# Seven quarter products for eight in both MLP stages of a decoder step

## The chip, the cores and the metric

The kernel runs on one core of a Trainium2 chip. The metric is the time of one execution on the device in microseconds (us). TensorE multiplies, VectorE, ScalarE and GpSimd do elementwise work (GpSimd reads no PSUM in this kernel), and SyncE (SP) issues most transfers. Each engine takes its own instructions in order; semaphores order the engines among one another.

## What is computed

One decoder step over 2048 prompt tokens and 64 sample tokens of 1024 features: projection, two attentions, output projection, MLP. The change touches the last two:

```
o = concat(oa, ob)
x = x + o @ w_o                       # x: 2112 x 1024, w_o: 1024 x 1024
u = relu(rmsnorm(x, g_mlp) @ w_up)    # w_up: 1024 x 4096
y = x + (u * u) @ w_down              # w_down: 4096 x 1024
```

All in float32. Each float32 operand is split as `hi` (rounded, written by ScalarE) and `lo` (the rest, subtracted by VectorE), and a product is three matmuls: hi*hi, hi*lo, lo*hi.

## The kernel before

`project`, `attend_fox`, `attend_dilated` and `attend_samples` (up to about 1910 us) are the same in both kernels. `finish` treats the tokens in two groups, of 8 and of 9 tiles of 128 tokens (the 17th tile holds the 64 sample tokens); for each group `join_heads` and then `mlp` run.

`join_heads`: `w_o` is loaded and split in 16 pieces, then for each tile TensorE turns the attention output (L2748), multiplies it by `w_o` (L2787 to L2789, 48 matmuls of 512 columns) and turns the normalized row block (L2757). VectorE adds PSUM to the tile of `x1` (L2727), ScalarE squares and scales it (L2664, L2666), GpSimd takes the power of -1/2 (L2683), VectorE multiplies by the gain (L2701), and ScalarE and GpSimd split the result into `h_hi`, `h_lo` (L2645, L2676). The first up-projection of the MLP (L2770 to L2772) is already issued in it. All 8 or 9 tiles of `x1`, `h_hi` and `h_lo` stay in SBUF.

`mlp`: 16 blocks of 256 hidden features (FBLK). SP loads each block of `w_up` and `w_down` in four pieces of 512 KB (L2861) as soon as VectorE has split the piece before it in the same buffer; ScalarE and VectorE split the pieces (L2882, L2964). Tokens go in chunks of up to 512 columns. For a chunk, TensorE does the up-projection into one of two PSUM buffers (L3008 to L3010), ScalarE applies relu (L2889), GpSimd squares (L2948), ScalarE and VectorE split u (L2893, L2971), and TensorE multiplies it by `w_down`, tile by tile, in 12 matmuls of 512 columns (L3031 to L3033). VectorE adds each tile's two halves of PSUM to `x1` in SBUF (L2988). TensorE does the next chunk's up-projection before the present chunk's down-projection, so the u of a chunk has a whole chunk's products as cover. SBUF holds the sums until the last block; only `y` is stored (L2873).

## Time and profile before

| | |
|---|---|
| time, median of 3 runs (lowest, highest) | 3653.38 us (3651.86, 3654.7) |
| span of the profiled execution | 3647.8 us |
| granted TensorE clock, mean over the span | 0.980 |
| TensorE busy | 3465.1 us (95%) |
| VectorE busy | 1491.2 us (41%) |
| ScalarE busy | 1123.8 us (31%) |
| GpSimd busy | 1099.6 us (30%) |

The span runs from the first to the last instruction of the profiled execution; the time of a run is 5.6 us more than the span. Matmuls overlap, so one lasts longer than the step from its start to the next one's. "PEclk" or the granted clock is the share of 2.4 GHz that TensorE was given: 1.0 is 2.4 GHz, 0.5 is 1.2 GHz. In a timeline, what stands in brackets is the idle time before an instruction and who ended it.

### The profile page before, as it was taken

Reading aid. Unit: us, or ns where it says so; the run is one execution under the profiler, and the core shown is the slowest. Engines: PE = TensorE matmul, PEld = TensorE weight load, DVE = VectorE, ACT = ScalarE, POOL = GpSimd, SP = SyncE. Lnnn points to the kernel's source line nnn. Section 1 sums busy time; section 2 is a strip of 40 time slices with the busy share of each in tenths; the row PEclk is TensorE's granted clock in tenths of the full one; section 3 lists DMA queues with packets and bytes.
Section 4 is the critical chain, followed back from the end, with each engine's and each line's share of the span. In section 5 each row is a group of like instructions: output and inputs, shape, how many; then the busy total and the mean of one; then the engine's idle time right before and its main releaser. Section 6 shows DMA issues by size and latency. Waiting matters only on the chain. (4 is left out here: it accounts for less than half of the span.)

```text
span 3647.8 us, 50724 instructions
## 1 busy us (share of the span) xinstructions
PE 3465.1 (95%) x18240; PEld 2687.8 (74%) x18240; DVE 1491.2 (41%) x2874; ACT 1123.8 (31%) x1664; POOL 1099.6 (30%) x1029
## 2 busy tenths in 40 slices
PE   7999999799997999899989999999999999999999
PEld 7987788555554666654437788888877888888888
DVE  2223333466545766243323434333333334343333
ACT  3322223245553667522214311111113211111111
POOL 1223456577775666501331100000101100000000
PEclk9999999899998999899989999999999999999999
DMA  5546667876655677489953211111113111111111
GB/s 194 200 164 205 215 209 217 204 200 195 189 163 149 171 201 208 162 323 331 321 190 135 76 51 46 46 46 46 46 70 136 47 47 46 46 46 46 34 35 64
DMA packets 301228, 503.45 MB, mean 138 GB/s; under 512 B 48594, under 2 KB 190420, under 8 KB 295636
## 3 DMA queue, kind: packets, MB, share of 16 engines
q1 hardware_dynamic: 264052, 366.09, 33.3%
q10 hardware_dynamic: 23032, 80.04, 6.5%
q0 software_dynamic: 13952, 54.80, 4.1%
q8 instruction: 115, 1.88, 0.2%
q14 instruction: 77, 0.63, 0.1%
HBM read 403.98 MB, written 164.50 MB: 156 GB/s over the span
## 5 line engine op out<-in xcount | busy, mean ns | idle before, releaser
L2988 DVE TENSOR_TENSOR fin_x<-mlp_y,fin_x 128x512 f32<-128x512 f32 x544 | 350.2, 686 | 756.4 <-PE mlp_y L3033 756.4
L2948 POOL TENSOR_TENSOR mlp_u<-fox_in_squares 128x1024 f32<-128x1024 f32 (+2 forms) x80 | 132.4, 1655 | 1319.0 <-ACT fox_in_squares L2889 1319.0
L3033 PE MATMUL mlp_y<-fin_w_hi,mlp_u_lo 128*128 128x512 f32 x1088 | 426.2, 392 | 0.0
L681 PE MATMUL proj_z<-proj_w_lo,proj_x_hi 128*128 128x512 f32 (+1 forms) x816 | 304.0, 373 | 0.0
L680 PE MATMUL proj_z<-proj_w_hi,proj_x_hi 128*128 128x512 f32 (+1 forms) x748 | 281.2, 376 | 11.1 <-DVE proj_w_lo L519 10.7
L682 PE MATMUL proj_z<-proj_w_hi,proj_x_lo 128*128 128x512 f32 (+1 forms) x748 | 276.0, 369 | 0.0
L3033 PEld LDWEIGHTS mlp_y<-fin_w_hi,mlp_u_lo 128*128 128x128 f32 x1088 | 201.3, 185 | 49.5
L3031 PE MATMUL mlp_y<-fin_w_hi,fox_in_w 128*128 128x512 f32 (+1 forms) x576 | 227.9, 396 | 4.6 <-DVE fin_x L2988 4.6
L2882 ACT ACTIVATE fin_w_hi<-fin_w_raw 128x1024 fp32r<-128x1024 f32 x124 | 128.2, 1057 | 320.9 <-PE mlp_y L3033 166.4
L3032 PE MATMUL mlp_y<-fin_w_lo,fox_in_w 128*128 128x512 f32 (+1 forms) x576 | 227.1, 394 | 0.0
L3008 PE MATMUL mlp_u_more<-fin_h_hi,fin_w_hi 128*128 128x512 f32 (+2 forms) x640 | 224.8, 351 | 2.1 <-PEq L55 2.1
L3009 PE MATMUL mlp_u_more<-fin_h_lo,fin_w_hi 128*128 128x512 f32 (+2 forms) x640 | 224.8, 351 | 0.0
L3010 PE MATMUL mlp_u_more<-fin_h_hi,fin_w_lo 128*128 128x512 f32 (+2 forms) x640 | 224.8, 351 | 0.0
L1707 DVE CUSTOM_DVE_ANT_0 dil_low<-dil_low,dil_in_allowed 128x512 f32<-128x512 f32 (+3 forms) x320 | 188.7, 637 | 88.1 <-PE dil_low L1800 87.4
L3009 PE MATMUL fin_u_first<-fin_h_lo,fin_w_hi 128*128 128x512 f32 (+2 forms) x608 | 213.2, 351 | 0.0
L3010 PE MATMUL fin_u_first<-fin_h_hi,fin_w_lo 128*128 128x512 f32 (+2 forms) x608 | 213.1, 350 | 0.0
L3008 PE MATMUL fin_u_first<-fin_h_hi,fin_w_hi 128*128 128x512 f32 (+2 forms) x608 | 213.0, 350 | 0.0
L2964 DVE TENSOR_TENSOR fin_w_lo<-fin_w_raw,fin_w_hi 128x1024 fp32r<-128x1024 f32 x124 | 149.0, 1222 | 138.8 <-ACT fin_w_hi L2882 138.8
L3031 PE MATMUL mlp_y<-fin_w_hi,mlp_u_hi 128*128 128x512 f32 x512 | 200.1, 391 | 2.5 <-DVE fin_x L2988 2.5
L3032 PE MATMUL mlp_y<-fin_w_lo,mlp_u_hi 128*128 128x512 f32 x512 | 199.8, 390 | 0.0
L2889 ACT ACTIVATE fox_in_squares<-fin_u_first 128x1024 f32<-128x1024 f32 (+2 forms) x40 | 34.9, 874 | 457.6 <-PE fin_u_first L3010 457.6
L681 PEld LDWEIGHTS proj_z<-proj_w_lo,proj_x_hi 128*128 128x128 f32 x816 | 155.7, 191 | 23.0
(319 smaller groups left out, 7619.5 us busy)
## 6 DMA issues: line engine op xcount, KB each, us to landing
samp_v_in<-in_cache_v POOLq DMA_DIRECT2D x128, 256.0 KB, 4.9
fin_w_raw<-in_w_up SPq DMA_DIRECT2D x64, 512.0 KB, 3.9
fin_w_raw<-in_w_down SPq DMA_DIRECT2D x64, 512.0 KB, 4.0
out_new_win_k<-in_win_k ACTq DMA_DIRECT2D x8, 4080.0 KB
out_new_win_v<-in_win_v ACTq DMA_DIRECT2D x8, 4080.0 KB
samp_k_in<-in_cache_k SPq DMA_DIRECT2D x80, 256.0 KB, 5.0
proj_x_hi<-scratch_xt SPq DMA_DIRECT2D x34, 512.0 KB, 4.9
proj_x_lo<-scratch_xt SPq DMA_DIRECT2D x34, 512.0 KB, 5.8
```

What stands on the lines that cost most here:

```text
L680: pe.matmul(out, x_hi[:, slot, xs], w_hi[p % 2][k][:, ws], start=(k == 0), stop=False)
L681: pe.matmul(out, x_hi[:, slot, xs], w_lo[p % 2][k][:, ws], start=False, stop=False)
L682: mm = pe.matmul(out, x_lo[:, slot, xs], w_hi[p % 2][k][:, ws], start=False, stop=(k == KC - 1))
L1707: dve.tensor_tensor_reduce(bank[:, 0:n], bank[:, 0:n], allowed[:, a:a + n], 1.0, -3e38, ALU.add, ALU.max, piece_max[:, p % 2, at:at + 1]). ...
L2964: dve.tensor_tensor(w_lo[:, par, q, :], w_raw[:, q % 2, :], w_hi[:, par, q, :].bitcast(F32), ALU.subtract).then_inc(w_split, 1)
L2988: dve.tensor_tensor(part, y_ps[(tiles * par + t) % 2][0:rows, q * D_G:(q + 1) * D_G], part, ALU.add).then_inc(y_added, 1)
L3008: pe.matmul(out, hi, h_hi[:, k, c0:c0 + n], start=(k == 0), stop=False)
L3009: pe.matmul(out, hi, h_lo[:, k, c0:c0 + n], start=False, stop=False)
L3010: mm = pe.matmul(out, lo, h_hi[:, k, c0:c0 + n], start=False, stop=(k == KC - 1))
L3031: pe.matmul(out, hi, w_hi[:, par, 2 + f, b_], start=(f == 0), stop=False)
L3032: pe.matmul(out, hi, w_lo[:, par, 2 + f, b_], start=False, stop=False)
L3033: mm = pe.matmul(out, lo, w_hi[:, par, 2 + f, b_], start=False, stop=(f == FB - 1))
```

## The change

`finish` is rewritten. There is now one `join_heads` over all 17 tiles, one `mlp_up` for all hidden features, and one `mlp_down`; between them data go through DRAM.

Both products of the MLP use a scheme with seven products of quarters in place of eight: with each operand cut into 2 x 2 quarters, sums and differences of the quarters of one operand (S) are multiplied by those of the other (T), and the four quarters of the result are sums of the seven products. The products run in the order 1, 5, 6, 2, 7, 3, 4 (`ORDER`). Some of the sums over products are left to PSUM: 1, 6, 7 and 4 accumulate in one bank without a reset, 5 and 3 in another, 2 in a third (`CHAIN`); each of the three has two buffers. A bank is read after each product whose running sum is wanted.

`join_heads` now also makes on GpSimd, for each pair of tiles, the four differences T of h (128 x 512 each) and stores all seven operands (`hc` in DRAM); `x1` is stored too. The sample tokens are left out of the scheme: their h is stored in `hs`, and they are multiplied in plain float32 with 64 stationary columns.

`mlp_up`: 32 steps (2 groups of 1024 tokens x 16 blocks of 256 features), each of 7 products of 4 x 3 matmuls of 512 columns. ScalarE reads four running sums from PSUM, VectorE three, in between they split the weights of later products, 7 ahead, in quarters of 128 x 512; GpSimd makes the four sums S of the weights two steps ahead, squares the four quarters of u and makes their four sums; SP stores the seven operands (`uc`). At the start of a group the seven h operands (1 MB each) are loaded and split. In the second group, sample products (16 of 128 columns) follow product 6.

`mlp_down`: 16 quarter-steps q (2 groups x 8 blocks of 512 features) of 4 units (256 tokens each), each unit with 7 products of 2 x 3 matmuls of 512 columns. VectorE adds each of the seven reads of PSUM (128 x 512) to the sums in SBUF, splits the u operands of the next unit in two parts (3 and 4 operands, 128 x 768 and 128 x 1024) and the seven `w_down` operands of the next q (128 x 1024), one or two per unit. ScalarE writes the `hi` parts only, GpSimd makes the four differences T of `w_down` in two buffers. The raw `w_down` of a q (2 MB) has one buffer. In the second group, 8 sample products of 512 columns follow unit 2.

The core of the diff (removed lines left out: they are the functions described above):

```diff
+ORDER = (1, 5, 6, 2, 7, 3, 4)
+POS = {k: i for i, k in enumerate(ORDER)}
+CHAIN = {1: 0, 6: 0, 7: 0, 4: 0, 5: 1, 3: 1, 2: 2}
+NP = len(ORDER)
+QUARTER = 4 * P
+N_GROUPS_T = 2
+PAIRS_T = TILES // 2 // N_GROUPS_T
+BLOCKS = D_FF // FBLK
+KBLOCKS = BLOCKS // 2
...
+            def store_pair(u):
+                g, at = divmod(u, PAIRS_T)
+                cols = slice(at * P, (at + 1) * P)
+                b = of_pair(u)
+                sp.wait_ge(hg_done, 2 * (2 * u + 2))
+                for k, src in ((1, b[0][0]), (2, b[1][0]), (3, b[1][1])):
+                    sp.dma_start(dram["hc"][g, POS[k], :, :, cols], src).then_inc(hg_sent[u % 2], 16)
+                for n, k in enumerate((5, 6, 7, 4)):
+                    sp.wait_ge(t_made, 4 * u + n + 1)
+                    sp.dma_start(dram["hc"][g, POS[k], :, :, cols], tc[:, n, :, :]).then_inc(tc_sent, 16)
...
+            def make_t(u):
+                (b11, b12), (b21, b22) = of_pair(u)
+                pool.wait_ge(hg_done, 2 * (2 * u + 2))
+                pool.wait_ge(tc_sent, 64 * u)
+                pool.tensor_tensor(tc[:, 0, :, :], b12, b11, ALU.subtract).then_inc(t_made, 1)
+                pool.wait_ge(t_made, 4 * u + 1)
+                pool.tensor_tensor(tc[:, 1, :, :], b22, tc[:, 0, :, :], ALU.subtract).then_inc(t_made, 1)
+                pool.tensor_tensor(tc[:, 2, :, :], b22, b12, ALU.subtract).then_inc(t_made, 1)
+                pool.wait_ge(t_made, 4 * u + 3)
+                pool.tensor_tensor(tc[:, 3, :, :], b21, tc[:, 1, :, :], ALU.subtract).then_inc(t_made, 1)
...
+def mlp_up(nc, c, dram, wr, wr_loaded, h_lo, h_loaded, o_in, spare):
...
+        def source(n, k):
+            return {1: a_raw(n, 0, 0), 2: a_raw(n, 0, 1), 4: a_raw(n, 1, 1),
+                    5: s_raw[0], 6: s_raw[1], 7: s_raw[2], 3: s_raw[3]}[k]
...
+            for n in range(STEPS_N):
+                if n + 2 < STEPS_N:
+                    sp.wait_ge(w_split, entry(n, 4) + 1)
+                    sp.wait_ge(s_made, 4 * (n + 1))
+                    if sampled(n):
+                        sp.wait_ge(s_done, n - BLOCKS + 1)
+                    load_w_up(sp, dram, wr, wr_loaded, n + 2)
+                if n > 0:
+                    for q in (C11, C22, C21):
+                        sp.wait_ge(sq_done, 4 * (n - 1) + SQUARES[q])
+                        store_quarter(n - 1, q)
+                if n > 0:
+                    for j in range(4):
+                        sp.wait_ge(su_made, 4 * (n - 1) + j + 1)
+                        store_quarter(n - 1, f"S{j + 1}")
+                if n >= BLOCKS:
+                    b = n - BLOCKS
+                    sp.wait_ge(s_out, b + 1)
+                    sp.dma_start(dram["us"][b // 2, :, b % 2, :], us_t[:, b % 2, :]).then_inc(s_sent[b % 2], 16)
+                if n == BLOCKS - 1:
+                    for k in ORDER:
+                        sp.wait_ge(product, entry(n, k) + 1)
+                        load_h(sp, dram, h_lo, h_loaded, 1, k)
...
+            for e in range(1, len(seq) + 2):
+                if e <= len(seq):
+                    n, k = seq[e - 1]
+                    if k in ACT_READS:
+                        act.wait_ge(product, e)
+                        bank = c_ps[0][n % 2]
+                        if k == 4:
+                            if n > 0:
+                                act.wait_ge(u_sent[C21], 16 * n)
+                                act.wait_ge(su_made, 4 * n)
+                            act.activation(u[:, C21, :], bank[:, :], ACT.Relu).then_inc(read_act, 1)
+                        else:
+                            if n > 0:
+                                act.wait_ge(read_dve, 3 * (n - 1) + {1: 1, 6: 3, 7: 2}[k])
+                            act.activation({1: t1, 6: t2, 7: t3[:, :]}[k], bank[:, :], ACT.Copy).then_inc(read_act, 1)
+                if e >= 2:
+                    n, k = seq[e - 2]
+                    if k in DVE_READS:
+                        relu(n, {2: C11, 7: C22, 3: C12}[k])
...
+            def make_su(n):
+                pool.wait_ge(sq_done, 4 * (n + 1))
+                if n > 0:
+                    pool.wait_ge(su_sent, 64 * n)
+                pool.tensor_tensor(su[:, 0, :], u[:, C12, :], u[:, C22, :], ALU.add).then_inc(su_made, 1)
+                pool.wait_ge(su_made, 4 * n + 1)
+                pool.tensor_tensor(su[:, 1, :], su[:, 0, :], u[:, C11, :], ALU.subtract).then_inc(su_made, 1)
+                pool.tensor_tensor(su[:, 2, :], u[:, C11, :], u[:, C12, :], ALU.subtract).then_inc(su_made, 1)
+                pool.wait_ge(su_made, 4 * n + 3)
+                pool.tensor_tensor(su[:, 3, :], u[:, C21, :], su[:, 1, :], ALU.subtract).then_inc(su_made, 1)
...
+            for e in range(1, len(seq) + 1):
+                n, k = seq[e - 1]
+                if k in DVE_READS:
+                    dve.wait_ge(product, e)
+                    q, t, bank, had = {2: (C11, t1, c_ps[2][n % 2], 1), 7: (C22, t3[:, :], c_ps[1][n % 2], 3),
+                                       3: (C12, t2, c_ps[1][n % 2], 2)}[k]
+                    dve.wait_ge(read_act, 4 * n + had)
+                    if n > 0:
+                        dve.wait_ge(su_made, 4 * n)
+                        if q in SENT:
+                            dve.wait_ge(u_sent[q], 16 * n)
+                    dve.tensor_tensor(u[:, q, :], bank[:, :], t, ALU.add).then_inc(read_dve, 1)
+                if e > H_LAG and seq[e - 1 - H_LAG][0] == BLOCKS - 1:
+                    lo_h(1, seq[e - 1 - H_LAG][1])
+                if e + AHEAD - 1 < len(seq):
+                    lo_w(e + AHEAD - 1)
 
...
+            def free_bank(n, k):
+                if k == 1 and n >= 2:
+                    pe.wait_ge(read_act, 4 * (n - 2) + 4)
+                elif k in (6, 7, 4):
+                    pe.wait_ge(read_act, 4 * n + ACT_READS[k] - 1)
+                elif k == 5 and n >= 2:
+                    pe.wait_ge(read_dve, 3 * (n - 2) + 3)
+                elif k == 3:
+                    pe.wait_ge(read_dve, 3 * n + 2)
+                elif k == 2 and n >= 2:
+                    pe.wait_ge(read_dve, 3 * (n - 2) + 1)
...
+            for e, (n, k) in enumerate(seq):
+                g = n // BLOCKS
+                if n % BLOCKS == 0:
+                    pe.wait_ge(h_split, NP * g + POS[k] + 1)
+                pe.wait_ge(w_split, e + 1)
+                free_bank(n, k)
+                out = c_ps[CHAIN[k]][n % 2][:, :]
+                for j in range(4):
+                    hi, lo = w_hi[e % RING][:, j, :], w_lo[e % RING][:, j, :]
+                    pe.matmul(out, hi, h_hi[POS[k]][:, j, :], start=(j == 0 and k in (1, 5, 2)), stop=False,
+                              skip_group_check=True)
+                    pe.matmul(out, hi, h_lo[POS[k]][:, j, :], start=False, stop=False, skip_group_check=True)
+                    mm = pe.matmul(out, lo, h_hi[POS[k]][:, j, :], start=False, stop=(j == 3 and k in (4, 3, 2)),
+                                   skip_group_check=True)
+                mm.then_inc(product, 1)
+                if k == 6 and sampled(n + 1):
+                    samples(n + 1)
+                if k == 4 and sampled(n + 1):
+                    turn_samples(n + 1)
...
+def mlp_down(nc, c, dram, wr, o_in, spare):
...
+    FILLS = [[], [(2, 0), (6, 1)], [(2, 2), (6, 3)], [(2, 4), (6, 5)]]
+    LATE = (2, 6)
...
+            for m in range(UNITS):
+                q, u = divmod(m, UNITS_Q)
+                g = q // KBLOCKS
+                if u == 0 and q + 1 < Q_N:
+                    sp.wait_ge(w_split, NP * (q + 1))
+                    if sampled(q):
+                        sp.wait_ge(s_done, q - KBLOCKS + 1)
+                    load_w(q + 1)
+                    if sampled(q + 1) and q + 1 > KBLOCKS:
+                        if q + 1 - KBLOCKS >= 2:
+                            sp.wait_ge(s_done, q + 1 - KBLOCKS - 1)
+                        load_us(q + 1)
+                if m >= 1 and m + 2 < UNITS:
+                    sp.wait_ge(product, NP * m)
+                    load_u(m + 2)
...
+            for m in range(UNITS):
+                fills = filled_in(m)
+                for pos, k in enumerate(ORDER):
+                    if m + 1 < UNITS and pos in (0, 4):
+                        hi_u(m + 1, pos // 4)
+                    if pos in fills:
+                        hi_w(fills[pos])
...
+            def make_t(q, which):
+                if q >= Q_N:
+                    return
+                pool.wait_ge(w_loaded, 16 * (q + 1))
+                over = {0: NP * (q - 1) + POS[7], 1: NP * (q - 1) + POS[4], 2: NP * q + POS[5],
+                        3: NP * q + POS[6]}[which]
+                if over >= 0:
+                    pool.wait_ge(w_split, over + 1)
+                if which > 0:
+                    pool.wait_ge(t_made, 4 * q + which)
+                half = slice(0, D_G), slice(D_G, D_MODEL)
+                b11, b12, b21, b22 = [raw[:, i, :, half[j]] for i in range(2) for j in range(2)]
+                to = t_raw[which % 2]
+                x, y = [(b12, b11), (b22, t_raw[0]), (b22, b12), (b21, t_raw[1])][which]
+                pool.tensor_tensor(to, x, y, ALU.subtract).then_inc(t_made, 1)
...
+            dve.wait_ge(xs_loaded, 32)
+            for m in range(UNITS):
+                q, u = divmod(m, UNITS_Q)
+                fills = filled_in(m)
+                late = filled_in(m - 1).get(6) if m > 0 else None
+                for pos, k in enumerate(ORDER):
+                    dve.wait_ge(product, NP * m + pos + 1)
+                    i, j, had = {1: (0, 0, 0), 6: (0, 1, 0), 7: (1, 1, 2), 4: (1, 0, 0), 5: (1, 1, 0), 2: (0, 0, 1),
+                                 3: (0, 1, 3)}[k]
...
+                    to = quarter(m, i, j)
+                    dve.tensor_tensor(to, c_ps[CHAIN[k]][m % 2][:, :], to, ALU.add).then_inc(dve_added, 1)
+                    if pos == 0 and late is not None:
+                        lo_w(late)
+                    if pos in (1, 5) and m + 1 < UNITS:
+                        lo_u(m + 1, pos // 5)
+                    if pos == 3 and 2 in fills:
+                        lo_w(fills[2])
...
+            def free_bank(m, k):
+                if k in (1, 5, 2):
+                    if m >= 2:
+                        pe.wait_ge(dve_added, NP * (m - 2) + {1: 7, 5: 6, 2: 4}[k])
+                else:
+                    pe.wait_ge(dve_added, NP * m + {6: 1, 7: 3, 4: 5, 3: 2}[k])
```

The listing goes, from the top, through `join_heads` (SP, GpSimd), `mlp_up` (SP, ScalarE, GpSimd, VectorE, TensorE) and `mlp_down` (SP, ScalarE, GpSimd, VectorE, TensorE).

## Rows read from the trace of the kernel before

**Rows 1.** The page: busy time, share of the span and instructions of each engine.
```profile
PE 3465.1 (95%) x18240; PEld 2687.8 (74%) x18240; DVE 1491.2 (41%) x2874; ACT 1123.8 (31%) x1664; POOL 1099.6 (30%) x1029
```

**Rows 2.** Windows (start:end, length, busy of each engine, clock, DMA share, GB/s).
```profile
1938.00:1946.00 8.00, 8.00 (x41) 6.69 (x40) 1.30 (x3) 2.90 (x4) 0.58 (x1) 1.00 1.02 413
2100.00:2150.00 50.00, 50.00 (x223) 41.39 (x222) 21.01 (x27) 8.31 (x8) 3.79 (x2) 1.00 0.14 43
```

**Rows 3.** Timeline of TensorE: starts and ends of the stages, two tiles of a join.
```profile
1913.15 1.94 PE L2748 MATMUL join_to<-all_ident,fox_in_w 128*128 128x128 f32 x8 [5.76 <-PEq L55]
1999.11 0.48 PE L2787 MATMUL fin_u_first<-fin_w_hi,join_o_hi 128*128 128x512 f32 x1
2011.83 0.48 PE L2787 MATMUL join_pr<-fin_w_hi,join_o_hi 128*128 128x512 f32 x1
2036.75 0.47 PE L3008 MATMUL mlp_u_more<-fin_h_hi,fin_w_hi 128*128 128x512 f32 x1 [1.12 <-PEq L55]
...
2726.38 0.39 PE L3033 MATMUL mlp_y<-fin_w_hi,mlp_u_lo 128*128 128x512 f32 x1
2865.94 0.41 PE L3008 MATMUL mlp_u_more<-fin_h_hi,fin_w_hi 128*128 128x384 f32 x1 [0.99 <-PEq L55]
3642.04 0.40 PE L3033 MATMUL mlp_y<-fin_w_hi,mlp_u_lo 128*64 128x512 f32 x1
```

**Rows 4.** Timeline of TensorE and VectorE within one stretch of the first MLP.
```profile
2295.93 0.39 PE L3033 MATMUL mlp_y<-fin_w_hi,mlp_u_lo 128*128 128x512 f32 x1
...
2302.05 0.39 PE L3033 MATMUL mlp_y<-fin_w_hi,mlp_u_lo 128*128 128x512 f32 x1
2302.28 0.39 PE L3008 MATMUL mlp_u_more<-fin_h_hi,fin_w_hi 128*128 128x512 f32 x1
2302.48 1.29 DVE L2988 TENSOR_TENSOR fin_x<-mlp_y,fin_x 128x512 f32<-128x512 f32 x2 [1.43 <-PE mlp_y L3033]
```

**Rows 5.** Groups by line, shapes apart: elementwise work of the finish.
```profile
L2988 DVE TENSOR_TENSOR fin_x<-mlp_y,fin_x 128x512 f32<-128x512 f32 x512 | 329.8, 686 | 746.0 <-PE mlp_y L3033 746.0
L2964 DVE TENSOR_TENSOR fin_w_lo<-fin_w_raw,fin_w_hi 128x1024 fp32r<-128x1024 f32 x124 | 149.0, 1222 | 138.8 <-ACT fin_w_hi L2882 138.8
L2971 DVE TENSOR_TENSOR mlp_u_lo<-mlp_u,fox_in_w 128x768 fp32r<-128x768 f32 x32 | 30.4, 949 | 2.2 <-ACT fox_in_w L2893 2.2
L2711 DVE TENSOR_TENSOR fin_w_lo<-join_h,fin_w_hi 128x512 fp32r<-128x512 f32 x16 | 11.0, 692 | 18.6 <-ACT fin_w_hi L2652 18.5
L2640 ACT ACTIVATE join_o_hi<-join_to 128x512 fp32r<-128x512 f32 x34 | 20.0, 595 | 74.7 <-PE fin_u_first L2789 36.2 <-PE join_pr L2789 31.3 <-PE join_to L2748 7.2
L2893 ACT ACTIVATE fox_in_w<-mlp_u 128x768 fp32r<-128x768 f32 x32 | 27.1, 847 | 58.1 <-POOL mlp_u L2948 58.1
L2948 POOL TENSOR_TENSOR mlp_u<-fox_in_squares 128x1024 f32<-128x1024 f32 x32 | 60.9, 1904 | 620.8 <-ACT fox_in_squares L2889 620.8
L1051 POOL TENSOR_TENSOR fox_acc<-fox_acc,fox_pT 128x512 f32<-128x512 f32 x80 | 99.9, 1279 | 12.6 <-ACT fox_pT L1098 9.3 <-POOL fox_acc L1047 1.9 <-POOL fox_acc L1051 1.4
```

**Rows 6.** Timeline: GpSimd and VectorE at the same time, both with SBUF operands alone.
```profile
2017.96 2.40 POOL L2676 TENSOR_TENSOR fin_h_lo<-join_hg,fin_h_hi 128x1024 fp32r<-128x1024 f32 x1 [2.21 <-ACT fin_h_hi L2645]
2018.87 3.71 DVE L2720 TENSOR_TENSOR fin_w_lo<-fin_w_raw,fin_w_hi 128x1024 fp32r<-128x1024 f32 x2 [2.52 <-ACT fin_w_hi L2660]
```

**Rows 7.** Timeline of TensorE: float32 products with 64 stationary columns (two records each).
```profile
1701.42 3.65 PE L2495 MATMUL samp_s<-samp_kT,samp_q_bd 128*64 128x512 f32 x16
1453.66 1.09 PE L1863 MATMUL dil_o<-dil_pT,dil_v_in 128*64 128x128 f32 x16
```

**Rows 8.** DMA issues: count, KB each, us from issue to landing.
```profile
fin_w_raw<-in_w_up SPq DMA_DIRECT2D x64, 512.0 KB, 3.9
fin_x<-in_x SPq DMA_DIRECT2D x1, 4096.0 KB, 15.6
```

**Rows 9.** Timeline of TensorE after an idle stretch in the first MLP.
```profile
2055.77 0.80 PE L3031 MATMUL mlp_y<-fin_w_hi,mlp_u_hi 128*128 128x512 f32 x1 [2.46 <-DVE fin_x L2988]
...
2059.25 0.40 PE L3033 MATMUL mlp_y<-fin_w_hi,mlp_u_lo 128*128 128x512 f32 x1
```

795 lines of the change are left out of this document (485 added, 310 removed).

## Prediction, made before the result was known

> **What bounds the kernel now.** I read the page first: TensorE is busy for 95% of the span, VectorE, the next, for 41% [rows 1]. The windows say that this is no average over unlike stages here: in the first MLP TensorE is busy for all of 50 us at full clock, VectorE for 21 us, GpSimd for 3.8 us, and the DMA engines are 14% busy [rows 2]. So before the change only TensorE's work counts in the two MLPs. The timeline gives the stages [rows 3]: join 1 from 1913.15 to 2036.75 (123.6 us), MLP 1 to 2726.6 (689.9), join 2 to 2865.9 (139.3), MLP 2 to 3642.3 (776.4), and 5.5 us for the last add and store. In all 1734.7 us of the span of 3647.8; what lies ahead of 1913.15 is untouched. The median run is 5.6 us over that span, and I add this at the end.
>
> **Prices.** A matmul of 512 columns starts 6.12/27 = 0.2267 us after the one before it [rows 4]. VectorE begins a read 0.20 us after the last matmul's successor starts [rows 4]. A read of 512 takes it 0.69 us, a split of 512 0.69, of 768 0.95, of 1024 1.22; ScalarE copies 512 from PSUM in 0.60; GpSimd takes 1.28 us for a sum of 512 and 1.90 for a square of 1024, so about 1.0 for one of 512 [rows 5], and 2.40 us for a difference of 1024 [rows 6]. A transfer of 512 KB lands after 3.9 us; large loads move at 413 GB/s when nothing else holds them up [rows 2, 8], so I take 2.6 us plus size/413: 2 MB in 7.7 us, a 0.9 MB unit behind it 2.2 us later. The 4 MB load in the join took 15.6 us, 2.8 more than this gives, so the price is a low one.
>
> **Part by part.**
>
> *Joins.* Tile starts lie 12.72 us apart, and the seventh tile begins at 1999.11, so 9.6 us go to the start [rows 3]. One join of 17 tiles: its last tile starts at 1913.15 + 9.6 + 16 x 12.72 = 2126.3, its products take 48 x 0.2267 = 10.9. Add, square, mean, power, scale, turn, gain and the store of `hs` follow with no product as cover, some 11.5 us, then the first split of h (2048 elements, twice 1.22, after 2.0 on ScalarE, and a weight) 5.0. First up-product at 2153.7: 240.5 us, where the two joins took 262.9 and had 19 us of up-projection in them. The stores and GpSimd's four differences per pair (5.1 us in 25.4) are covered by the tiles.
>
> *Up.* 32 steps x 84 x 0.2267 = 609.4 us. To this comes a wait that the old kernel has not. Product 3 may not enter its bank until VectorE has read it for C22, and for that VectorE needs ScalarE's copy of the running sum after product 7, which is the product just ahead: 0.20 + 0.60 + 0.05 + 0.69 + 0.05 = 1.6 us per step with TensorE idle, 51 us. (The other bank waits have a whole product, 2.7 us, between read and reuse.) Samples: 16 calls of 128 columns are 32 records; 16 records take 1.09 us [rows 7], so 2.2 us and 0.2 for the turn, 16 times: 38 us. GpSimd has 8 sums and 4 squares per step, 14.2 us, with some 0.8 between dependent ones.
>
> GpSimd and VectorE get in each other's way: the first of two splits of 1024, which take 1.22 each, was done 2.5 us after its start, because a GpSimd difference ran until 2020.36 [rows 6]. For these 1.5 us VectorE advanced by almost nothing. So the 7 splits of 0.69 come on top of GpSimd's 15.0: 19.8 us, still under the 20.6 of a step. I take nothing in steady steps; bounds 0 and 1.5 us a step (48 us). The Trainium skill (SBUF — State Buffer, Who interferes with whom) has the rule: a VectorE instruction with two SBUF inputs and a GpSimd one that reads SBUF exclude each other, and a read with one input in PSUM does not. The trace agrees for the split; by the rule VectorE's seven adds are free of it.
>
> At the start seven splits of h (2.45) and of weights (0.69) on VectorE, 22 us, beside 8 sums of GpSimd (10.2) stand against 16 us of products: 13 us lost (bounds 5 and 16). When the group changes the same splits come on top of a step's load, while 7 MB arrive at 413 GB/s: 18 us (bounds 5 and 25). Up in all: 609 + 51 + 38 + 31 = 729 us.
>
> *Handover.* After the last product: relu, square, four sums, store: 12 to 13 us. Then the first 2 MB of `w_down` (7.7), a unit, differences T and splits. VectorE splits all seven weights and both parts of the first unit, 10.7 us, before its first add, with T's 2.4 us operations between them, while the third product waits for that add. TensorE gets past its second product about 41 us after the last up-product, 38 of them lost (bounds 28 and 45).
>
> *Down.* 64 units x 42 x 0.2267 = 609.4 us. VectorE per unit: 7 x 0.69 + 0.95 + 1.22 + 7/4 x 1.22 = 9.14 us against 9.52 of products. A product may enter a bank only after the read two products back, so lumps count: with a weight split at positions 0 and 3 the add of position 2 ends 0.4 us too late. I take 0.35 us a unit, 22 us (bounds 0 and 50).
>
> The largest term is one wait in SP's queue. Take T = 0 at a q's first unit. SP waits there for the last split of the present q's weights, which stands on VectorE behind the add of position 3 and ends at 7.7. Then it issues the next 2 MB of weights, and behind them, in the same queue, the u of unit 2. They land at 15.4 and 17.6; ScalarE copies the first part by 18.5. VectorE wants that part at 13.5, in unit 1 behind the add of position 1, and everything behind it on VectorE stands. GpSimd has begun its second difference at 18.1 and holds the split until 20.5. The split ends at 21.4, the next add at 22.1; the product of position 4, due at 15.3, starts then. 6.8 us idle, after which TensorE runs at the lower of its two levels for a time: after 2.46 us of idling, 8 starts took 3.48 us where 1.81 are due, 1.6 us lost [rows 9]. 14 of 16 q load in this way: 14 x 8.4 = 118 us (bounds: 4.9 idle if the split is first at the port and the clock stays, 69 us; 9 us idle by the 4 MB row's rate, 150 us). The Trainium skill (DMA: Bandwidth & Descriptors, Queues, rings and completion order) says that an engine consumes one ring's descriptors in order; by it the unit can't overtake the weights.
>
> The third and fourth differences fall into units 2 and 3 and block a split each: 2.5 us per q, 38 us for 15 (bounds 0 and 60). Samples: 8 calls are 16 records, 3.65 us [rows 7], 8 times: 29 us. Down: 609 + 22 + 118 + 38 + 29 = 816 us. Last add and store of 1 MB: 6.
>
> **Sum.** 240.5 + 729 + 38 + 816 + 6 = 1829.5 us against 1734.7: 95 us longer. Span 3743, time 3748 us. The MLPs' 1466 us become 1219 us of products, the joins give 22 more; the samples take 67 back, and 298 us go to waits.
>
> **Rivals.**
> 1. *Faster: the unit's data come in time.* If the part of u were there at 13.5 and GpSimd held nobody up, 118 + 38 us fall away, and about 25 of start, change and handover: 3748 - 181 = 3567 us. For it speak the idle DMA engines (14% busy [rows 2]); against it the queue order, worked out from instructions and not from a trace. It wins from the point where 95 us of the waits, 6.8 us per q, are not there. Chance 0.20, partial cases included.
> 2. *Slower still: short waits cost clock and the shared port binds the up stage.* Each step's 1.6 us of idling may be followed by a slow stretch as 2.46 us were [rows 9]: up to 32 x 1.6 = 51 us, and GpSimd's 19.8 us may stretch to 22: some 25 more. 3748 + 76 = 3824 us. Against it: 1.6 us is shorter than any idle time for which I have a slow row. Chance 0.16.
> 3. *The change doesn't do what it says in the second stage:* VectorE can't keep up with the seven adds and sets the pace alone. It has 9.14 of 9.52 us, so this comes to more than my 22 us only if its instructions have gaps of over 0.05 us each: 64 x 0.6 = 38 us more, 3786. This is within the forecast's own range.
> 4. *No change:* partial gains of rival 1 that meet 3653 +- 7: chance 0.06.
>
> The forecast with its own range of 3690 to 3800 has 0.58. Slower by over 0.2% (about what a measurement of this kernel can tell from no change) then has 0.58 + 0.16 = 0.74, faster 0.20, same 0.06. For 8 in 10 the range goes from 3600, which takes in half of the faster cases, to 3840.
>
> **What would show it.** Right: in the down stage a pause of TensorE of 5 to 9 us, 14 times some 50 us apart, ended by VectorE, which waited for ScalarE, which waited for a transfer of `uc`; in the up stage 32 pauses of 1.6 us ahead of product 3, ended by VectorE; steps of 20.6 and 23 us; VectorE's SBUF splits longer than 0.69 and 1.22 us on average, its adds not. Wrong: units of 9.5 to 10 us throughout, the transfer of a unit landing within 10 us of its issue beside one of 2 MB, or a mean clock under 0.95 in the up stage (rival 2).

## The result, and the profile after

The changed kernel takes 3779.46 us (median of 4 runs, 3766.95 to 3783.39) beside 3654.04 us for the kernel before (3651.86 to 3656.09): ratio 1.0325, 95% interval 1.0299 to 1.0351. Run again beside later kernels it gave 1.0335 (1.0297 to 1.0373). The forecast was 3748.

The page of the changed kernel, busy time of the engines, answers to [rows 1]:

```profile
PE 3362.9 (89%) x17168; PEld 2500.3 (66%) x17168; DVE 1847.9 (49%) x3132; ACT 1320.9 (35%) x2077; POOL 1668.9 (44%) x1431
```

TensorE has 1072 instructions fewer and works 102 us less, and yet the span grew from 3647.8 to 3781.7 us: its share fell from 95% to 89%. What it waited for after 1900 us (engine, line and tile that waited, what released it: us in total, times, longest):

```profile
PE down_c L3468 <- DVE down_acc L3421: 129.0, 31, 8.4
PE up_c L3163 <- DVE up_u L3115: 68.8, 32, 8.3
PE down_c L3468 <- DVE down_u_lo L3396: 26.6, 1, 26.6
PE up_c L3163 <- DVE fox_in_w L3098: 15.5, 1, 15.5
```

Timeline of TensorE at the edges of the stages, for [rows 3], with two neighbouring waits of the up stage in the middle:

```profile
1927.39 0.87 PE L2809 MATMUL join_to<-all_ident,fox_in_w 128*128 128x128 f32 x3 [5.71 <-PEq L55]
2172.71 0.77 PE L3163 MATMUL up_c<-up_h_hi,fox_in_w 128*128 128x512 f32 x1 [15.55 <-DVE fox_in_w L3098]
...
2263.03 0.47 PE L3163 MATMUL up_c<-up_h_hi,up_w_hi 128*128 128x512 f32 x1 [1.56 <-DVE up_u L3115]
2283.94 0.47 PE L3163 MATMUL up_c<-up_h_hi,fox_in_w 128*128 128x512 f32 x1 [1.56 <-DVE up_u L3115]
...
2935.80 0.77 PE L3468 MATMUL down_c<-fox_in_w,down_u_hi 128*128 128x512 f32 x1 [26.60 <-DVE down_u_lo L3396]
2948.70 0.77 PE L3468 MATMUL down_c<-down_w_hi,down_u_hi 128*128 128x512 f32 x1 [8.36 <-DVE down_acc L3421]
```

The last matmul of the up stage starts at 2908.8, the last of the down stage at 3774.9. So the join takes 245.3 us to the first up-product (forecast 240.5), the up stage 736.1 (729), handover and down stage 866.0 (38 + 816 = 854), the tail 6.9 (6). Together 1854.3 us, forecast 1829.5, before 1734.7.

Another 14.2 us stand ahead of the join, which begins at 1927.4 and not 1913.15. The code there is the same in both kernels. Of the eleven traces of the experiments, all with that code, the join starts between 1907.65 and 1935.86, while the up stage and the changed kernel's own down stage repeat within 3 us. The totals scatter alike in both kernels: 3643 to 3667 us over all runs of the kernel before, 3764 to 3786 us for the changed one. I therefore compare stages, and count these 14 us as scatter and not as the change's. For 8.4 of them the trace has a wait of TensorE for a load of the dilated stage; the rest has no cause that I can name, and of the kernel before there is a single trace.

Now the down stage. One pause with its causes, timelines of SyncE, ScalarE, GpSimd, VectorE and TensorE (start, duration, instruction, idle time before and what ended it; the first line is the first matmul of the q, and the 34.10 us of SyncE run over four issues, of which the first counts here):

```profile
3042.34 0.39 PE L3468 MATMUL down_c<-down_w_hi,down_u_hi 128*128 128x512 f32 x1
...
3049.83 0.38 SPq L3254 DMA_DIRECT2D fin_wr<-in_w_down  x1
3050.26 34.10 SPq L3261 DMA_DIRECT2D down_u_lo<-scratch_uc  x4
...
3057.81 2.34 POOL L3377 TENSOR_TENSOR down_t_raw<-fin_wr 128x1024 f32<-128x1024 f32 x1 [27.00 <-DMA fin_wr<-in_w_down]
3060.32 2.35 POOL L3377 TENSOR_TENSOR down_t_raw<-fin_wr,down_t_raw 128x1024 f32<-128x1024 f32 x1 [0.17 <-POOL down_t_raw L3377]
...
3059.95 0.84 ACT L3343 ACTIVATE down_u_hi<-down_u_lo 128x768 fp32r<-128x768 f32 x1 [20.06 <-DMA down_u_lo<-scratch_uc]
...
3055.03 0.69 DVE L3421 TENSOR_TENSOR down_acc<-down_c,down_acc 128x512 f32<-128x512 f32 x1 [0.67 <-PE down_c L3470]
3060.82 2.66 DVE L3396 TENSOR_TENSOR down_u_lo<-down_u_lo,down_u_hi 128x768 fp32r<-128x768 f32 x1 [5.11 <-ACT down_u_hi L3343]
3063.41 1.27 DVE L3421 TENSOR_TENSOR down_acc<-down_c,down_acc 128x512 f32<-128x512 f32 x2
...
3064.23 0.77 PE L3468 MATMUL down_c<-down_w_hi,down_u_hi 128*128 128x512 f32 x1 [6.52 <-DVE down_acc L3421]
...
3074.09 2.39 POOL L3377 TENSOR_TENSOR down_t_raw<-fin_wr 128x1024 f32<-128x1024 f32 x1 [11.43 <-DVE fox_in_w L3390]
3074.48 2.82 DVE L3396 TENSOR_TENSOR down_u_lo<-down_u_lo,down_u_hi 128x768 fp32r<-128x768 f32 x1
3078.05 0.47 PE L3468 MATMUL down_c<-down_w_hi,down_u_hi 128*128 128x512 f32 x1 [1.87 <-DVE down_acc L3421]
3079.76 2.37 POOL L3377 TENSOR_TENSOR down_t_raw<-fin_wr,down_t_raw 128x1024 f32<-128x1024 f32 x1 [3.28 <-DVE down_w_lo L3390]
3080.10 0.69 DVE L3421 TENSOR_TENSOR down_acc<-down_c,down_acc 128x512 f32<-128x512 f32 x1 [0.47 <-PE down_c L3470]
```

Read it from the top. The 2 MB of weights are issued at 3049.83 and the u of a unit 0.4 us behind them; the weights are there at 3057.8, the u at 3059.95. VectorE had nothing else it was allowed to do from 3055.7 on, because the split of u is next in its program. The split then takes 2.66 us where [rows 5] has 0.95: GpSimd's second difference runs until 3062.7. TensorE idles 6.5 us. This occurs 14 times, 6.3 to 7.8 us each, 93 us in all. The shorter pause of 1.8 to 1.9 us comes 15 times, 28 us: the third difference (3074.09) holds a 768-wide split for 2.82 us. The fourth (3079.76) meets no split, and the add beside it takes its usual 0.69 us.

### The profile page after: what moved, and what is told of

It reads as the page before. It is cut to its first block and busy times, and to the rows that moved or that the text cites. A ratio compares the mean times of both kernels' runs of the same rounds, so it can differ in the third digit from the quotient of the medians.

```text
span 3781.7 us, 50478 instructions
## 1 busy us (share of the span) xinstructions
PE 3362.9 (89%) x17168; PEld 2500.3 (66%) x17168; DVE 1847.9 (49%) x3132; ACT 1320.9 (35%) x2077; POOL 1668.9 (44%) x1431
## 5 line engine op out<-in xcount | busy, mean ns | idle before, releaser
L3468 PE MATMUL down_c<-down_w_hi,down_u_hi 128*128 128x512 f32 x808 | 339.7, 420 | 112.5 <-DVE down_acc L3421 112.5
L3421 DVE TENSOR_TENSOR down_acc<-down_c,down_acc 128x512 f32<-128x512 f32 x448 | 304.9, 686 | 162.7 <-PE down_c L3470 162.7
L3469 PE MATMUL down_c<-down_w_lo,down_u_hi 128*128 128x512 f32 x808 | 333.3, 412 | 0.0
L3470 PE MATMUL down_c<-down_w_hi,down_u_lo 128*128 128x512 f32 x808 | 331.6, 410 | 0.0
L3163 PE MATMUL up_c<-up_h_hi,up_w_hi 128*128 128x512 f32 x672 | 269.0, 400 | 58.4 <-DVE up_u L3115 56.3
L3468 PEld LDWEIGHTS down_c<-down_w_hi,down_u_hi 128*128 128x128 f32 x808 | 163.4, 202 | 174.0 <-issue 130.0
L3166 PE MATMUL up_c<-up_h_hi,up_w_lo 128*128 128x512 f32 x672 | 264.0, 393 | 0.0
L3165 PE MATMUL up_c<-fin_h_h_lo,up_w_hi 128*128 128x512 f32 x672 | 263.8, 393 | 0.0
L3396 DVE TENSOR_TENSOR down_u_lo<-down_u_lo,down_u_hi 128x768 fp32r<-128x768 f32 (+1 forms) x128 | 190.1, 1485 | 79.3 <-ACT down_u_hi L3343 79.3
L3163 PEld LDWEIGHTS up_c<-up_h_hi,up_w_hi 128*128 128x128 f32 x672 | 127.6, 190 | 96.7 <-issue 59.3
L3469 PEld LDWEIGHTS down_c<-down_w_lo,down_u_hi 128*128 128x128 f32 x808 | 163.2, 202 | 33.9
L681 PEld LDWEIGHTS proj_z<-proj_w_lo,proj_x_hi 128*128 128x128 f32 x816 | 156.0, 191 | 23.2
```

What stands on the lines that cost most here:

```text
L681: pe.matmul(out, x_hi[:, slot, xs], w_lo[p % 2][k][:, ws], start=False, stop=False)
L3163: pe.matmul(out, hi, h_hi[POS[k]][:, j, :], start=(j == 0 and k in (1, 5, 2)), stop=False, skip_group_check=True)
L3165: pe.matmul(out, hi, h_lo[POS[k]][:, j, :], start=False, stop=False, skip_group_check=True)
L3166: mm = pe.matmul(out, lo, h_hi[POS[k]][:, j, :], start=False, stop=(j == 3 and k in (4, 3, 2)), skip_group_check=True)
L3396: dve.tensor_tensor(lo, lo.bitcast(F32), hi.bitcast(F32), ALU.subtract).then_inc(u_split, 1)
L3421: dve.tensor_tensor(to, c_ps[CHAIN[k]][m % 2][:, :], to, ALU.add).then_inc(dve_added, 1)
```

## Experiments

Stage lengths are read from each kernel's timeline of TensorE: the up stage from its first to its last product start, the handover to the first product of the down stage, the down stage to its last product. The pauses are the total of "down_c <- down_acc" in the waits; they take in the second idle time of the handover (8.4 us in the changed kernel, 8.2 in e1). Where I speak of starts at half clock, they are matmul starts 0.40 to 0.70 us apart in the timeline with no idle time between, and their loss is counted against 0.2267 us.

| kernel | ratio to before (95%) | up | handover | down | pauses in down |
|---|---|---|---|---|---|
| changed kernel | 1.0325 (1.030-1.035) | 736.1 | 27.0 | 839.1 | 129.0 |
| e1_u_first | 1.0077 (1.005-1.010) | 736.6 | 26.8 | 732.5 | 60.9 |
| e2_up_order | 1.0219 (1.020-1.024) | 693.2 | 27.0 | 839.9 | 127.6 |
| e3_t_small | one run, 3727.2 us | 736.0 | 27.1 | 774.3 | 83.2 |
| e4_adds_small | one run, 3731.4 us | 735.9 | 26.8 | 795.8 | 115.5 |
| e5_u_after_wait | 1.0169 (1.014-1.020) | 736.2 | 26.9 | 778.4 | 89.0 |
| e6_t_pieces | 0.9942 (0.992-0.996) | 736.4 | 24.4 | 697.6 | 33.5 |
| e7_handover | one run, 3674.5 us | 736.8 | 19.1 | 736.6 | 58.5 |
| e8_best | 0.9804 (0.977-0.984) | 694.0 | 19.3 | 694.9 | 30.7 |
| e9_again | 1.0335 (1.030-1.037) | 736.1 | 27.0 | 837.4 | 129.1 |
| e10_w_early | 1.0151 (1.011-1.020) | 736.5 | 26.8 | 769.0 | 72.3 |
| e11_best2 | 0.9741 (0.971-0.977) | 694.3 | 19.3 | 674.9 | 11.8 |

**The order in SyncE's queue (e1).**

```diff
 for m in range(UNITS):
+    if m >= 1 and m + 2 < UNITS:
+        sp.wait_ge(product, NP * m)
+        load_u(m + 2)
     if u == 0 and q + 1 < Q_N:
         sp.wait_ge(w_split, NP * (q + 1))
         ...
         load_w(q + 1)
         ...
-    if m >= 1 and m + 2 < UNITS:
-        sp.wait_ge(product, NP * m)
-        load_u(m + 2)
```

> In the down stage SyncE issues the u of unit m+2 before it waits for the last weight split and issues the next 2 MB of w_down; nothing else changes. Theory A (the queue order makes the pause): the pause of 6.5 us after the fourth product, 14 times in the stage, goes, and with it the slow-clock stretch behind it. My term for it was 118 us; the trace of the changed kernel allows 14 x 6.5 = 91 us of idling alone and up to 14 x 11 = 154 us with the clock (its down windows have a granted clock of 0.90). Time 3779 - 118 = 3661 us, 3625 to 3690. GpSimd's first two differences then fall beside running products and may cost a new pause of up to 2.5 us per q. Theory B (VectorE's seven adds set the pace, rival 3): the pause only moves, the q period stays at 50 to 51 us, time 3740 to 3780. Theory C (the clock is low for another cause, not for the pauses): idling falls by 91 us but the clock of the down windows stays near 0.90, time about 3688.

Measured: 3675.1 us, down stage 106.6 us shorter. Moving three lines takes back most of what the change lost. The granted clock, in windows over the down stage of the changed kernel and of this one (start:end, length, busy of TensorE, its weight loads, VectorE, ScalarE, GpSimd, clock, DMA share, GB/s):

```profile
2990.00:3600.00 610.00, 510.42 (x2017) 393.11 (x2016) 429.27 (x501) 158.69 (x173) 108.62 (x46) 0.90 0.34 126
```
```profile
2960.00:3600.00 640.00, 589.15 (x2480) 452.08 (x2480) 539.83 (x612) 197.47 (x210) 145.54 (x57) 0.98 0.39 142
```

0.90 became 0.98, so the low clock came with the pauses, and theory C is out. Theory B is out too. The stage's 106.6 us are 68 of pauses and 37 of starts at half clock (they lost 50 us before, 13 now). Beside the 8.2 us of the handover 52.7 us of pauses remain, two per q of 1.4 to 2.8 us.

**How much is order and how much is the late issue (e5, e10).** e1 moved the u past a wait and past 2 MB. e5 keeps the wait and swaps only the two transfers:

```diff
 sp.wait_ge(w_split, NP * (q + 1))
 ...
+if m >= 1:
+    sp.wait_ge(product, NP * m)
+    load_u(m + 2)
 load_w(q + 1)
 ...
-if m >= 1 and m + 2 < UNITS:
+if m >= 1 and m + 2 < UNITS and (u > 0 or q + 1 == Q_N):
```

> As the changed kernel, but of the two transfers that SyncE issues after its wait for the last weight split, the u of unit 2 goes first and the 2 MB of w_down second; the wait itself stays where it is. It tells apart what the 2 MB ahead cost and what the late issue costs. Theory A1 (the 2 MB ahead are it): the u lands 5 us after its issue instead of 9.7, its split starts some 5 us earlier and no longer meets GpSimd's second difference, the main pause falls from 6.5 us to 0 to 1.6 us, and the down stage is 14 x 5 = 70 us to 106 us shorter (839 to 733 us was the gain of e1_u_first). Theory A2 (the late issue is it): the pause keeps over 4 us, the stage is less than 40 us shorter.

Measured: down stage 60.7 us shorter, between the two theories. The main pause is still 3.2 to 5.1 us (3.6 in the median), and it now stands ahead of the unit's last product and no longer ahead of its fifth. VectorE and TensorE of e5 in one such pause:

```profile
3179.61 0.95 DVE L3399 TENSOR_TENSOR down_u_lo<-down_u_lo,down_u_hi 128x768 fp32r<-128x768 f32 x1
...
3185.88 2.39 DVE L3393 TENSOR_TENSOR down_w_lo<-fin_wr,down_w_hi 128x1024 fp32r<-128x1024 f32 x1 [3.47 <-ACT down_w_hi L3339]
...
3189.02 0.47 PE L3471 MATMUL down_c<-down_w_hi,down_u_hi 128*128 128x512 f32 x1 [4.62 <-DVE down_acc L3424]
```

The u is in time, its split starts at 3179.61 without waiting. Two adds later VectorE reaches the first weight split of the next q, and that one waits for the 2 MB themselves (issued at 3174.13, copied by ScalarE at 3184.79). So the pause has two causes in line: the u, and two adds later the weights behind whose transfer it stood. My argument had only the first. Putting the u first also delays the weights: they land 9.3 to 11.2 us after their issue here, and 7.7 to 9.2 us after it in e1, where the u has long been there. In e10 the pair is issued earlier, in the old order:

```diff
-sp.wait_ge(w_split, NP * (q + 1))
+sp.wait_ge(w_split, NP * q + 6)
+sp.wait_ge(t_made, 4 * (q + 1))
```

> The changed kernel with one wait of SyncE weakened: the next 2 MB of w_down are issued when the last split that reads this buffer (the sixth of the q) and GpSimd's fourth difference are done, and no longer after the seventh split, which reads GpSimd's tile and not this buffer. The order of the two transfers stays, the u of unit 2 behind the 2 MB. Both then start some 8 to 10 us earlier, at the q's first product. Theory A2' (what counts is when the pair of transfers is there, for the u of unit 2 and, one product later, for the first weight split of the next q, where e5 still waited 4.5 us): both waits go, the main pause falls from 6.5 us to under 1.5 us, down stage 839 -> 700 to 735 us, at or under e1's 732. Theory A1' (the order in the queue is what costs): the u still lands behind the 2 MB and the pause keeps over 3 us, stage over 770.

Measured: main pause 2.4 to 2.7 us, once 3.9, stage 769.0 us (70 less), above my range of 700 to 735. The issue moved by 4 us and not by 8 to 10: the sixth split itself stands on VectorE behind the first add of the q (SyncE issued at 3170.00, that add began at 3168.15). Counted from the q's first matmul, the issue moved from 7.5 to 3.4 us, the landing of the u from 17.6 to 13.6, and the pause from 6.5 to 2.5: the same 4 us each. So the time at which the pair lands sets the pause, and theory A1' (over 3 us left) falls, if narrowly: its bound for the stage was 770.

**GpSimd's part (e3, e6).** In e3 GpSimd's differences are cut short.

```diff
-pool.tensor_tensor(to, x, y, ALU.subtract).then_inc(t_made, 1)
+w = D_G if q == 0 else 8
+pool.tensor_tensor(to[:, :, 0:w], x[:, :, 0:w], y[:, :, 0:w], ALU.subtract).then_inc(t_made, 1)
```

> GpSimd's four differences of w_down are made on 8 columns of each half instead of 512 from the second q on, which leaves that part of the result out. What GpSimd costs in the down stage goes; the queue order stays. Theory A: the main pause shortens by at most 1.5 to 2.5 us (the wait of the u split for the second difference), and the second pause of 1.9 us per q goes; with its clock some 60 us less, 3700 to 3740. Theory B (VectorE alone sets the pace): under 15 us. If GpSimd's port were the cause of the whole pause: over 120 us.

Measured: 3727.2 us, stage 64.8 us shorter. The short pause is gone, the main one is 4.8 to 6.5 us. In the changed kernel the 768-wide splits were stretched, whose inputs both lie in SBUF; the adds, which read PSUM, were not, and neither were the 1024-wide splits, which no difference met (groups of VectorE in the down stage, shapes apart):

```profile
L3421 DVE TENSOR_TENSOR down_acc<-down_c,down_acc 128x512 f32<-128x512 f32 x430 | 292.6, 686 | 152.1 <-PE down_c L3470 152.1
L3396 DVE TENSOR_TENSOR down_u_lo<-down_u_lo,down_u_hi 128x768 fp32r<-128x768 f32 x62 | 104.8, 1691 | 79.3 <-ACT down_u_hi L3343 79.3
L3390 DVE TENSOR_TENSOR down_w_lo<-fin_wr,down_w_hi 128x1024 fp32r<-128x1024 f32 x41 | 49.8, 1214 | 0.0
```

The adds take 686 ns as in [rows 5], the 768-wide split 1691 ns in place of 949, because two of its four per q meet a difference. e6 takes e1 and makes each difference in four pieces, which the theory of exclusion for one instruction at a time says should be enough.

```diff
-pool.tensor_tensor(to, x, y, ALU.subtract).then_inc(t_made, 1)
+for cc in range(2):
+    for at in range(0, D_G, 256):
+        a = slice(at, at + 256)
+        pool.tensor_tensor(to[:, cc, a], x[:, cc, a], y[:, cc, a], ALU.subtract).then_inc(t_made, 1)
```

The counts of `t_made` that others wait for are multiplied by four.

> e1_u_first with each of GpSimd's differences of 1024 columns made as four of 256. In e1_u_first some 29 pauses of 1.8 us in the down stage remain, 53 us, each ended by a VectorE add that stood behind a split that a GpSimd difference of 2.4 us had held. Theory A (the two exclude each other for one instruction at a time): VectorE gets in between the pieces, a split is held for at most one piece of some 0.7 us, and most of the 53 us and their clock go: down stage 732.5 -> 680 to 705 us. Theory B (GpSimd keeps the port while it has work queued, or the split's bandwidth is halved for as long): pauses stay at 1.5 us and over, stage over 720 us; GpSimd's pieces cost 4 x some 0.7 us in place of 2.4, so it could even be longer.

Measured: stage 697.6 us, 34.9 less than e1; ratio 0.9942, slightly under the kernel before. The 768-wide split is back at 1004 ns:

```profile
L3399 DVE TENSOR_TENSOR down_u_lo<-down_u_lo,down_u_hi 128x768 fp32r<-128x768 f32 x56 | 56.2, 1004 | 0.0
L3380 POOL TENSOR_TENSOR down_t_raw<-fin_wr 128x256 f32<-128x256 f32 x111 | 115.0, 1067 | 379.8 <-DMA fin_wr<-in_w_down 356.0 <-DVE down_w_lo L3393 21.4 <-DVE fox_in_w L3393 2.4
```

Two timelines of e6 show what becomes of a piece:

```profile
3040.02 0.74 POOL L3380 TENSOR_TENSOR down_t_raw<-fin_wr 128x256 f32<-128x256 f32 x1 [23.65 <-DMA fin_wr<-in_w_down]
3040.72 2.41 POOL L3380 TENSOR_TENSOR down_t_raw<-fin_wr 128x256 f32<-128x256 f32 x2
3041.07 1.48 DVE L3393 TENSOR_TENSOR down_w_lo<-fin_wr,down_w_hi 128x1024 fp32r<-128x1024 f32 x1 [0.71 <-ACT down_w_hi L3336]
```

A piece that meets no split takes 0.72 to 0.75 us, four of them 2.9 us where one operation took 2.4. The mean is 1067 ns because a piece that meets a split is held in its turn, up to 1.8 us; the split meanwhile waited only for the piece before (1.48 us in place of 1.22). GpSimd has the time, except at the handover: there the second idle time grew from 8.2 to 12.6 us and the first fell from 26.8 to 24.4. Theory B, the port kept while work is queued, is out. The Trainium skill (SBUF — State Buffer, Who interferes with whom) has VectorE work with two SBUF inputs and GpSimd work that reads SBUF contend for one shared port pair, which it calls an exclusive lock; these rows agree, and add that for this pair the lock goes over with each instruction.

**VectorE's adds (e4).** The seven adds per unit go over 256 columns in place of 512.

```diff
-dve.tensor_tensor(to, c_ps[CHAIN[k]][m % 2][:, :], to, ALU.add).then_inc(dve_added, 1)
+dve.tensor_tensor(to[:, 0:256], c_ps[CHAIN[k]][m % 2][:, 0:256], to[:, 0:256], ALU.add).then_inc(dve_added, 1)
```

> VectorE's seven adds per unit in the down stage go over 256 columns instead of 512, which leaves half of the sums out. Each add then takes some 0.4 us instead of 0.69, 2 us less per unit of 9.14. Theory A (transfers and queue order): only the coupling term (0.35 us a unit, 22 us) and a little of the catching up after a pause fall away, time 3745 to 3775. Theory B (VectorE's adds set the pace): most of 64 x 2 = 128 us come back, 3650 to 3700.

Measured: 3731.4 us, stage 43.3 us shorter, 0.68 us a unit, neither the 22 us of theory A nor most of 128. The main pauses stay (6.0 to 7.1 us), the short ones fall from 1.87 to 1.3 us, and the clock of the window 2990 to 3600 is 0.93 and not 0.90. Of the 43.3 us 13.5 are pauses, 20 starts at half clock, which no longer follow the short pauses, and 9 are starts 0.27 to 0.40 us apart, which is the coupling. The adds are not the pace, but they come between a late split and the product, at two places per q.

**The up stage (e2).** Product 2 moves between 7 and 3, and the counts of reads follow:

```diff
-ORDER = (1, 5, 6, 2, 7, 3, 4)
+ORDER = (1, 5, 6, 7, 2, 3, 4)        # in mlp_up alone
-pe.wait_ge(read_dve, 3 * n + 2)      # product 3
+pe.wait_ge(read_dve, 3 * n + 1)
```

> The up stage alone takes its products in the order 1, 5, 6, 7, 2, 3, 4, so that a whole product (2.7 us) lies between the read for C22 and product 3. Theory A (bank wait through ScalarE's copy and VectorE's read): the 32 pauses of 1.56 us go, steps go from 20.9 to about 19.4 us, 32 x 1.56 = 50 us less: 3729 us. Theory B (GpSimd's or VectorE's load, coupled by the port, sets the step): the step stays over 20.3 us because another wait comes in the place, gain under 20 us: 3760 or more. If the pauses also cost clock, more than 50 us come back.

Measured: 3729.7 us, up stage 42.9 us shorter. All pauses of 1.56 us are gone. In their place, in the steps without samples, product 7 now waits for ScalarE's copy after product 6:

```profile
PE up_c L3167 <- ACT fox_in_squares L3011: 16.5, 17, 2.5
```

This is 0.78 us in each of 15 steps; the product that I moved away had covered it, which my expectation left out. A step without samples takes 20.2 us (20.9 to 21.0 before), one with samples 21.4 (23.2). Theory B (gain under 20 us) is out, and theory A had the cause right and the size too large; that the median meets its 3729 us is luck, since the stage gave 43 us and not 50.

**Handover (e7).** On top of e1, the first 2 MB of `w_down` are issued in the last step of the up stage, and the last four splits of the first q stand between the first adds.

```diff
+if n == STEPS_N - 1:                  # SyncE, up stage
+    sp.wait_ge(w_split, NP * STEPS_N)
+    sp.wait_ge(s_made, 4 * STEPS_N)
+    sp.wait_ge(s_done, BLOCKS)
+    load_w_down(sp, dram, wr, w_loaded, 0)
-            load_w(0)                 # SyncE, down stage
...
-            for j in range(3, NP):
-                lo_w(j)
...
+                    if m == 0 and pos < NP - 3:
+                        lo_w(3 + pos)
```

> e1_u_first, and at the handover between the stages two things: the first 2 MB of w_down are loaded in the last step of the up stage, as soon as its weight buffer is free, and VectorE makes the last four weight splits of the first q between its first adds instead of ahead of them. The handover in the changed kernel: 27.0 us idle, one product pair, 8.4 us idle. Theory: the first part was 12 to 13 us of last reads and stores of u and then 7.7 us of the 2 MB; with the 2 MB gone from it, the first idle time falls by 5 to 8 us, and the second from 8.4 to under 3. In all 10 to 14 us less than e1_u_first's 26.8 + 8.2. If the drain of the up stage's stores and the start of the new phase are what counts, the first part stays at 25 us or more.

Measured: the handover falls from 26.8 to 19.1 us, by the 7.7 us that I had for 2 MB. The second idle time of 8.2 us turns into four pauses of 0.5 to 1.7 us, 4.3 in all. Counted from the last up-matmul, the second q starts 69.3 us later, where it was 80.3 in e1: 11 us gained, as expected. The down stage is not shorter all the same (736.6 beside 732.5), because the 15 q behind the first, whose code is the same in both, take 7.4 us more. Most of it is clock: there the starts at half clock lose 14.9 us in e7 and 8.5 in e1, at pauses of nearly the same length. With one trace each, the net 3.6 us say little against the handover's own 11.

**All together (e8, e11), and the changed kernel again (e9).**

> All four together: the u ahead of the weights, product 2 between 7 and 3 in the up stage, GpSimd's differences in the down stage in pieces, and the handover. If the gains add: against the changed kernel -107 (e1) -43 (e2) -12 (handover) -30 (pieces), 3575 us and under the kernel before (ratio about 0.98). If they overlap because VectorE's 9.14 of 9.52 us per unit becomes the bound: ratio 0.99 to 1.0. If the pieces don't work: 3605 us, 0.988.

> The changed kernel itself once more, beside the next two on one chip: 3767 to 3784 us again, ratio to the kernel before 1.030 to 1.035. Its stages should repeat within 1 us (up 736, handover 27, down 839), while the stretch ahead of the join, whose code is the same in both kernels, has begun the join anywhere from 1907.7 to 1935.9 us in the traces so far; if this start differs again from 1927.4 while the stages repeat, then the 14 us that the first trace of the changed kernel shows ahead of the join are not the change's.

> e8_best with the weakened wait of e10 added. In e8 the down stage takes 695 us, with 30.7 us of pauses. If the pauses that are left are waits for the first weight split behind its load, 10 to 25 us go: 670 to 685 us, ratio to the kernel before 0.973 to 0.978. If they come from GpSimd's pieces beside the splits, nothing changes: 690 to 697 us, ratio 0.980.

In e9 the time repeats (3779.56 us), and so do the up stage and the handover; the down stage is 1.6 us shorter. Its join began at 1929.96, only 2.6 us from the first trace, so this pair does not show the scatter ahead of the join; the other ten traces do. e8 is e2, e6 and e7 in one and takes 3581.7 us, 7 more than if the gains added up; e11 adds the wait of e10 and takes 3557.3 us, ratio 0.9741: 2.6% faster than the kernel before. Its waits:

```profile
PE down_c L3486 <- DVE down_u_lo L3414: 18.9, 1, 18.9
PE up_c L3178 <- ACT fox_in_squares L3022: 17.4, 17, 3.2
PE up_c L3178 <- DVE fox_in_w L3113: 14.7, 1, 14.7
PE down_c L3486 <- DVE down_acc L3436: 11.8, 26, 6.4
```

The down stage has 11.8 us of pauses left of 129.0, 6.4 of them in the first unit, and takes 674.9 us; products and samples alone are 638. It is 20 us shorter than in e8, in the range of e11's first theory: waits for the first weight split were left.

## Why the prediction was right, point by point

The sign, the size and the places were right; 3748 was 31 us low. Against the profiled span, 3743 beside 3781.7, 39 us are missing: 14.2 ahead of the join, 4.8 in the join, 7.1 in the up stage, 12.0 in handover and down stage, 0.9 in the tail. The 5.6 us that I added to the span are 1.7 in this kernel's profiled run and -2.2 against its median: I had set one run's span beside a median of others. That the time came out 8 us nearer than the span is luck.

- *Join.* 245.3 us for 240.5. The tiles were right (the last one's products start 213.0 us after the join's start, forecast 213.2). The last part, from the end of the join products to the first up-product, was mis-sized: 21.4 us for 16.5, of which 15.55 are idling behind the split on VectorE.
- *Up.* The wait before product 3 was forecast at 1.6 us and is 1.56 in 29 of 32 steps; e2 showed its cause. In the other three, at the start and at the group change, it is 7.1 to 8.3 us. A step takes 20.9 to 21.0 us, not 20.6, one with samples 23.2, forecast 23. The first step is 12 us longer than the others (forecast 13), the two at the group change together 19.5 us (18). The clock was 1.00 beside the pauses of 1.56 us (window 2200 to 2480), so rival 2 did not occur.
- *Handover.* 27.0 + 8.4 us and 3 of clock, forecast 38.
- *The queue.* 6.8 us idle forecast, 6.3 to 7.8 measured, 14 times, ended by the chain named: transfer, ScalarE, split held by GpSimd, add. In the pause shown above, counted from the q's first matmul (3042.34), the weights are issued at 7.5 (forecast 7.7) and there at 15.5 (15.4), the u is there at 17.6 (17.6), the second difference starts at 18.0 (18.1), and the product at 21.9 (22.1). With 25 us of clock the term is 118 us, as forecast. What failed here is the last step of the argument, that the u alone is late: with the u in time, the first weight split of the next q waits too (e5). It would have made rival 1 (3567 us) unreachable by the u alone (e1: 3675). The sum was untouched, because the weights land while VectorE still waits for the u: their split (3064.61 in the trace) then starts without a wait.
- *GpSimd beside the splits.* The third difference holds a split once per q, as forecast; the fourth meets none (3079.76 above), which the argument had wrong. The term came out larger all the same, 50 us for 38, because its clock was missing: the 15 pauses of 1.87 us (28 us) were each followed by 7 or 8 starts at half clock, 22 us, for which I had no row and no term. Behind the 14 main pauses such starts cost 1.8 us each, forecast 1.6.
- *Coupling.* It was put at 22 us. Starts 0.27 to 0.40 us apart lose 12 us in the changed kernel and 3 with halved adds (e4), so it is about 9. The stage's 839.1 us are then 609.4 of products, 29 of samples, 129.0 of pauses, 50 of half clock, 12 of these starts, and 9 spread over the other starts (0.2286 us apart on average, not 0.2267) and the edges of the pauses.
- *Rival 3* is out by e4 and e1: with e1 VectorE does the same work in 732.5 us, in e11 in 674.9.
- *Rival 1* gave 3567 us for a kernel without these waits. e11 comes to 3557, but with the 43 us of the up order, which rival 1 did not hold; without them it would be some 3600. What stays in e11 is the handover (19.3 and 6.4 us), the short waits for ScalarE in the up stage, and the slower starts of the coupling term.

The Trainium skill's rule that one ring is consumed in order (DMA: Bandwidth & Descriptors, Queues, rings and completion order) agrees with the traces: u behind 2 MB landed 9.7 us after its issue (3050.26 to 3059.95), u ahead of them in e5 4.4 us after (3173.77 to 3178.16). In the 14 main pauses the u landed 2.2 to 3.7 us behind the weights, never ahead of them.

What stays open: which short pauses cost clock. In the changed kernel all 15 pauses of 1.87 us were followed by starts at half clock. In e1 a pause of 1.9 us in the second to sixth q was followed by none, and in e7, where code and pauses are the same there, by 7 or 8 in all five. In e10 10 of the 15 pauses of 1.8 to 1.9 us have them. So neither the length of a pause nor the pattern of pauses around it decides alone, and the gains of e1, e5 and e10, read from one trace each, hold some luck of this kind (7 us between e1 and e7). Open too is the start of the join, which differs by up to 28 us between traces of the same code.

## What to carry to other kernels

When an engine is brought close to full, read its program as a queue: each late operand stops everything behind it. Follow each transfer to the first instruction that needs it, and then also to the second, since the next one may be nearly as late. Before an arithmetic saving is given up, look whether its loss is a matter of order: here seven products for eight cost 3.3%, and the same products with loads issued earlier, two products swapped and one operation cut in four gained 2.6% (e11).
